# Earlier splits of gate weights, more gate products in the first slots, and gate tiles stored by ScalarE's queue

## The chip, the cores and the metric

One core of one Trainium2 chip. The metric is the device time of one execution of the kernel in microseconds (us), the median of several runs; smaller is better.

## The reference, cut to what matters

One layer over 2048 tokens of 1024 channels. One input projection feeds three token mixers (pooling, forgetting attention, a state-space layer); each is gated, lifted to 1024 channels, weighted by a per-channel sigmoid gate and summed; then an output projection and a layer norm.

```python
z = jnp.einsum('bsd,de->bse', x, w_in) + b_in
(za, ga, zq, zk, zv, zf, gb, zc, gc, zg) = jnp.split(z, IN_SPLITS, axis=-1)
...
# fox_attention, per head h of 8 (64 wide), for blocks of 128 queries:
scores = jnp.einsum('bqhd,bkhd->bhqk', qi, k) * scale
bias = jnp.transpose(fqi, (0, 2, 1))[..., None] - fk[:, :, None, :]
logits = jnp.where(mask[None, None], scores + bias, -jnp.inf)
p = jax.nn.softmax(logits, axis=-1)
return jnp.einsum('bhqk,bkhd->bqhd', p, v)
...
gates = jax.nn.sigmoid(zg.astype(jnp.float32)).reshape(b, s, N_BRANCHES, D_MODEL)
merged = (gates[:, :, 0] * (y_a @ w_up_a) + gates[:, :, 1] * (y_b @ w_up_b) + gates[:, :, 2] * (y_c @ w_up_c))
out = jnp.einsum('bsd,de->bse', merged, w_out)
return layer_norm(DEEPNORM_ALPHA * x + out, ln_g, ln_b)
```

The last 3072 of the projected columns, zg (24 tiles of 128), are the logits of the merge gates. Only merging needs them, so the kernel computes them inside the attention.

## The kernel before, in words

Three stages follow one another: `stage_project` (to about 598 us of the span), `stage_attend` (to about 1615 us) and `stage_merge`. The change touches `stage_attend` and its planner `fill_plan` (L1255).

**The attention of a head** goes over 16 tiles of 128 queries, t = 0 to 15, with t + 1 blocks of 128 keys each. For every t:

- TensorE (`queries`) forms the logits into five PSUM banks, in pieces of 512 keys.
- VectorE (`logits`, L1704) adds the forget bias, writes `s_sb` and takes the row's negated maximum (L1718).
- ScalarE (`weights_of`, L1620) takes the exponential of the row.
- The row is cut into chunks of 8 key blocks: one chunk up to t = 7, two from t = 8, so 24 chunks in a head. ScalarE writes a chunk's high half as float16 (`high_halves`, `p_hi`, L1628), VectorE its low half (`p_lo`, L1779).
- SP's queue turns each half by a transposing transfer (`transposes`, L1461 and L1467: `turn_hi`, `turn_lo`); ScalarE and VectorE copy the results into `pt_hi` (`high_turned`, L1633) and `pt_lo` (`low_turned`, L1724). `p_hi`, `p_lo`, `turn_hi`, `turn_lo` have two buffers each, used by turns of chunks.
- For each pair of tiles p TensorE forms the values (`values`, L1838) from `pt_hi` and `pt_lo`, in slot t = 2p + 3 (p = 7 after the last slot). ScalarE then copies half of the result (`low_rows`, `o_low`, L1591).

The program order of ScalarE in slot t is: exponential of t; `gates(t-1)`; `p_hi` of the first chunk of t; on odd t from 3 `low_rows`; `split_w`; `pt_hi` of the first chunk of t-1; `p_hi` of the second chunk; `pt_hi` of the second chunk of t-1. VectorE in slot t has the logits of t+1, `p_lo`, on odd t the output, `split_w`, `pt_lo` of t-1.

**The gate products** fill what TensorE has over. In each head 6 gate tiles j of 128 columns are made for one half of the tokens (heads 0 to 3 the upper half, heads 4 to 7, "phase 1", the other; at the turn between them x is loaded and split again). A tile is two pieces (c = 0, 1) of 512 tokens, a piece is 24 matmuls (L1868), so a head has 12 pieces and 288 matmuls. `fill_plan` writes out by hand how many stand in each slot: "start", 0 to 15 (after the queries of t+1 and the values of the slot), "end" (after slot 15) and "tail" (after the last values). "start" stands before the first queries in heads 0 to 3 and behind them in heads 4 to 7. `ends[s]` lists the pieces that end in slot s; `gates(s)` passes them through a tanh into `g_out[c]` (L1580), and after c = 1 ScalarE's queue issues the load of the weights of tile j+2 (L1388).

**The weights of a tile** lie twice (j % 2). A loaded tile is split into `w_hi` by ScalarE (L1571) and `w_lo` by VectorE (L1688), and TensorE waits for both. `fill_plan` puts the split of tile j+2 into slot s + 3 (s + 2 from s = 12, "end" past 15), where s is the slot in which tile j's second piece ends; tile 1 is split at the head's start. By the planner's arithmetic:

```
                   start    0    1    2    3    4    5    6    7    8    9   10   11   12   13   14   15  end tail
matmuls before        14    8   10   10   11   12   13   13   14   15   15   16   17   18   18   20   20   30   14
piece that ends                  0         1         2         3    4         5    6         7    8    9   10   11
split of tile          1                                  2                   3              4         5    6
```

(The first piece of tile 2 begins with matmul 96, of tile 3 with 144, of tile 4 with 192, of tile 5 with 240.) Read off the plan: tile 2 is split in slot 6 and begins in slot 7; tile 3 is split in slot 10 and begins in slot 10; tile 4 is split and begins in slot 13; tile 5 is split and begins in slot 15; tile 6, the next head's first, is split in "end".

**The store of a gate tile** `gateT<-g_out` (256 KB, L1453) is issued by SP, between the transposing transfers of the high and the low half of the slot's first chunk.

At the end of a head POOL loads the next head's keys and queries once the last queries are formed (L1490, L1491), the bias row, and the values; ScalarE and VectorE split the keys and queries (`split_kq`, L1598 to L1600, L1747, L1750).

Of the kernel before, what the change touches and what calls it, by code (L numbers as in the profile page):

```python
# [26 lines left out]
P = 128  # L27
# [3 lines left out]
HALF = S // 2  # L31
BANK = 512
NCH = HALF // BANK
WINDOWS = (2, 4, 8, 16)
HEADS = 8
# [1219 lines left out]
def fill_plan():  # L1255

    per_piece = 3 * KT  # L1260
    total = G_TILES * NCH * per_piece
    slots = ["start", *range(Q_TILES), "end", "tail"]
    counts = {"start": FILL_START, "end": FILL_END, "tail": FILL_TAIL}
    rest = total - sum(counts.values())

    def share(t):

        return rest * (FILL_BASE * t + t * (t - 1) // 2) // (FILL_BASE * Q_TILES + Q_TILES * (Q_TILES - 1) // 2)

    for t in range(Q_TILES):  # L1270
        counts[t] = share(t + 1) - share(t)
    ends, splits, done = {s: [] for s in slots}, {s: [] for s in slots}, 0
    splits["head"] = [1]
    for n, s in enumerate(slots):
        before, done = done, done + counts[s]
        for piece in range(before // per_piece, done // per_piece):
            ends[s].append(piece)
            if piece % NCH == NCH - 1 and piece // NCH + 2 <= G_TILES:
                at = s + (3 if s < 12 else 2)
                splits[at if at < Q_TILES else "end"].append(piece // NCH + 2)  # L1280
    assert done == total
    return counts, ends, splits
# [4 lines left out]
G_TILES = T_GATE // PHASE_HEADS  # L1287
FILL_START, FILL_END, FILL_TAIL, FILL_BASE = 14, 30, 14, 12
S_PIECES = sum(-(-(t + 1) // 4) for t in range(Q_TILES))
# [20 lines left out]
def stage_attend(nc, io, scr, kept, ident, mask, x_hi, x_lo, x_raw, gw_hi, gw_lo, gw_raw):  # L1310
# [4 lines left out]
    with ExitStack() as ctx:  # L1315
# [77 lines left out]
        def _(sp):  # L1393
# [43 lines left out]

            def body(phase, at, in_phase, last=False, turn=False):
                now = (1 - phase) * HALF

                def gate_pieces(slot):
                    for piece in fill_ends[slot]:
                        j, c = divmod(piece, NCH)
                        if turn and j == G_TILES - 1:
                            load_x(c)
                        if last and j == G_TILES - 1:
                            if c == 0:
                                sp.wait_ge(x_lo_used, 2 * NCH * T_GATE - NCH + 1)
                                load_wo(sp, kept, io["w_out"], 0)
                            else:  # L1450
                                continue
                        sp.wait_ge(g_ready, at(G_TILES * NCH, piece + NCH + 1))
                        sp.dma_start(scr["gateT"][bass.ds(in_phase(G_TILES * P, j * P), P), now + c * BANK:now + (c + 1) * BANK],  # L1453
                                     g_out[c][:]).then_inc(g_stored[c], 16)

# [23 lines left out]
            with sp.Fori(0, PHASE_HEADS - 1) as i:  # L1479
                body(0, lambda k, c: i * k + c, lambda k, c: i * k + c)  # L1480
            body(0, lambda k, c: (PHASE_HEADS - 1) * k + c, lambda k, c: (PHASE_HEADS - 1) * k + c, turn=True)
            with sp.Fori(0, PHASE_HEADS - 1) as i:
                body(1, lambda k, c: i * k + (c + PHASE_HEADS * k), lambda k, c: i * k + c)
            body(1, lambda k, c: (HEADS - 1) * k + c, lambda k, c: (PHASE_HEADS - 1) * k + c, last=True)

# [69 lines left out]
        def phases(eng, begin, body):  # L1555


            begin()
            with eng.Fori(0, PHASE_HEADS - 1) as i:
                body(lambda k, c: i * k + c, lambda k, c: i * k + c)  # L1560
            body(lambda k, c: (PHASE_HEADS - 1) * k + c, lambda k, c: (PHASE_HEADS - 1) * k + c, turn=True)
            with eng.Fori(0, PHASE_HEADS - 1) as i:
                body(lambda k, c: i * k + (c + PHASE_HEADS * k), lambda k, c: i * k + c)
            body(lambda k, c: (HEADS - 1) * k + c, lambda k, c: (PHASE_HEADS - 1) * k + c, last=True)

        @block.scalar
        def _(act):
# [5 lines left out]
            def gates(at, in_phase, slot, last=False, turn=False):  # L1573
                for piece in fill_ends[slot]:
# [7 lines left out]
                    if c == NCH - 1 and not (last and j + 2 >= G_TILES):  # L1582
                        if turn and j + 2 >= G_TILES:
                            load_w(act, (T_HALF + j + 2 - G_TILES) * P, j % 2)
                        else:
                            load_w(act, in_phase(G_TILES * P, (T_HALF + j + 2) * P), j % 2)

            def low_rows(at, p):
# [26 lines left out]

            def body(at, in_phase, last=False, turn=False):
                def weights_of(t):
# [21 lines left out]
                for part in chunks(0):  # L1639
                    high_halves(0, *part)  # L1640
                gates(at, in_phase, "start", last, turn)
                for t in range(1, Q_TILES):
                    weights_of(t)
                    gates(at, in_phase, t - 1, last, turn)
                    before = chunks(t - 1)
                    for i, part in enumerate(chunks(t)):
                        high_halves(t, *part)
                        if i == 0:
                            if t % 2 and t >= 3:
                                low_rows(at, (t - 3) // 2)  # L1650
                            for j in splits(t, last):
                                split_w(at, j)
                        if i < len(before):
                            high_turned(t - 1, *before[i])
                gates(at, in_phase, Q_TILES - 1, last, turn)
                for part in chunks(Q_TILES - 1):
                    high_turned(Q_TILES - 1, *part)
                if last:
                    act.wait_ge(p_low, HEADS * CHUNKS_HEAD + 2)
# [9 lines left out]
                if last:  # L1669
                    for g in range(YG):  # L1670
                        act.wait_ge(kept.prod, g + 1)
                        act.activation(group(kept.y_hi, g), kept.mix[g][:], ACT.Copy).then_inc(kept.y_high, 1)
                low_rows(at, 7)
                if last:
                    high_wu(EARLY_SPLIT - 1)
                if turn:
                    high_x(0)
                gates(at, in_phase, "tail", last, turn)
                if turn:
                    high_x(1)  # L1680
# [4 lines left out]
        def _(dve):  # L1685
# [79 lines left out]

            def body(at, in_phase, last=False, turn=False):
                dve.wait_ge(f_loaded, at(16, 16))
# [3 lines left out]
                for t in range(Q_TILES):  # L1771
                    if t + 1 < Q_TILES:
                        logits(at, t + 1)
                    before = chunks(t - 1) if t else []
                    for i, (n, b0, nb) in enumerate(chunks(t)):
# [5 lines left out]
                        if i == 0:  # L1781
                            if t % 2 and t >= 3:
                                output(at, (t - 3) // 2, last)
                            for j in splits(t, last):
                                split_w(at, j)
                        if i < len(before):
# [678 lines left out]
```

## Time and profile before

| | |
|---|---|
| three runs | 2002.78 us median (1995.27 to 2010.6) |
| the profiled execution | 1986.59 us |
| its span, first to last instruction | 1985.0 us |
| TensorE / VectorE / ScalarE / GpSimd busy | 91% / 62% / 42% / 23% of the span |
| mean granted TensorE clock | 0.962 |
| from the first queries of head 0 to the last gate matmul | 602.5 to 1608.1 us |

The span starts with the first instruction; 1.6 us of the profiled execution lie around it. Times in the rows are counted from the span's start. An engine that idles is not by that the bound: what counts is the wait that ends last.

### The profile page before, as it was taken

The numbers are of one execution on the slowest core, as the hardware profiler recorded it, in microseconds if no ns is written. First come the engines' busy times: TensorE is split into PE (matmuls) and PEld (weight loads), VectorE is DVE, ScalarE is ACT, GpSimd is POOL, SyncE is SP. The second block draws the span as 40 slices with busy tenths as digits, with TensorE's granted clock in tenths as the row PEclk, the third lists the DMA queues.
The fourth block names the chain that finished last, engine by engine and source line by source line (L and its number), as shares of the span: only waits on it lengthen the run. The fifth ranks groups of instructions, "written<-read, shape, count | busy, mean of one in ns | idle before, by whom it ended". The sixth has DMA issues, their size and how long they took to land. (4 is left out here: it accounts for less than half of the span.)

```text
span 1985.0 us, 30017 instructions
## 1 busy us (share of the span) xinstructions
PE 1805.1 (91%) x9469; PEld 1542.0 (78%) x9469; DVE 1223.3 (62%) x2485; ACT 842.4 (42%) x1184; POOL 455.8 (23%) x586
## 2 busy tenths in 40 slices
PE   9999999999998879789798797888988889999998
PEld 7987887988877767677576575776767778999997
DVE  4557234854257647567475684665756669777666
ACT  3122122211227746567465675565665743121111
POOL 2919910695000000000000001000001002322332
PEclk9999999999999989999999898999999999999999
DMA  7222355223256876867769678677688797566642
GB/s 226 96 86 85 101 181 150 86 99 120 89 150 150 165 159 150 193 150 150 174 145 199 195 151 169 154 165 173 143 185 181 158 280 257 172 192 176 190 127 91
DMA packets 408628, 310.65 MB, mean 156 GB/s; under 512 B 304377, under 2 KB 354105, under 8 KB 405177
## 3 DMA queue, kind: packets, MB, share of 16 engines
q1 hardware_dynamic: 383952, 219.33, 44.0%
q0 software_dynamic: 15152, 63.06, 12.0%
q10 hardware_dynamic: 9424, 27.11, 4.8%
q8 instruction: 41, 0.67, 0.2%
q14 instruction: 59, 0.48, 0.1%
HBM read 164.05 MB, written 73.47 MB: 120 GB/s over the span
## 5 line engine op out<-in xcount | busy, mean ns | idle before, releaser
L1868 PE MATMUL g_ps<-x_lo,w_hi 128*128 128x512 f32 x768 | 230.9, 430 | 95.3 <-DVE w_lo L1688 91.4
L1868 PE MATMUL g_ps<-x_hi,w_hi 128*128 128x512 f32 x768 | 310.4, 404 | 0.0
L1868 PE MATMUL g_ps<-x_hi,w_lo 128*128 128x512 f32 x768 | 308.7, 402 | 0.0
L1868 PEld LDWEIGHTS g_ps<-x_lo,w_hi 128*128 128x128 f32 x768 | 154.7, 207 | 138.3 <-issue 92.8
L1779 DVE SCALAR_TENSOR_TENSOR p_lo<-s_sb,p_hi 128x1024 f16<-128x1024 f32 (+2 forms) x192 | 175.1, 912 | 115.2 <-DMA turn_lo<-p_lo 97.1
L1511 POOL DMA_DIRECT2D mixT<-y_out x63 | 40.1, 636 | 852.5 <-DVE y_out L1733 698.7
L1628 ACT ACTIVATE p_hi<-s_sb 128x1024 f16<-128x1024 f32 (+2 forms) x192 | 154.0, 802 | 132.8 <-DMA turn_hi<-p_hi 123.1
L1704 DVE CUSTOM_DVE_ANT_0 s_sb<-s_ps,f_row 128x512 f32<-128x512 f32 (+3 forms) x288 | 160.7, 599 | 79.7 <-PE s_ps L1821 78.0
L1633 ACT ACTIVATE pt_hi<-turn_hi 128x1024 fp32r<-128x1024 f16 (+2 forms) x192 | 153.2, 798 | 87.8 <-DMA turn_hi<-p_hi 87.6
L1724 DVE TENSOR_SCALAR pt_lo<-turn_lo 128x1024 fp32r<-128x1024 f16 (+2 forms) x192 | 117.6, 613 | 106.9 <-DMA turn_lo<-p_lo 106.5
L1620 ACT ACTIVATE s_sb<-s_sb,neg_max 128x128 f32<-128x128 f32 (+15 forms) x128 | 153.2, 1197 | 58.4 <-DVE neg_max L1718 57.6
L1868 PEld LDWEIGHTS g_ps<-x_hi,w_lo 128*128 128x128 f32 x768 | 149.2, 194 | 30.8
L1868 PEld LDWEIGHTS g_ps<-x_hi,w_hi 128*128 128x128 f32 x768 | 149.3, 194 | 30.3
L904 PE MATMUL tile_ps<-x_hi,w_hi 128*128 128x512 f32 x528 | 164.5, 393 | 0.0
L904 PE MATMUL tile_ps<-x_hi,w_lo 128*128 128x512 f32 x528 | 162.7, 389 | 0.0
L904 PE MATMUL tile_ps<-x_lo,w_hi 128*128 128x512 f32 x528 | 162.6, 389 | 0.0
L2292 PE MATMUL u_ps<-y_hi,wu_hi 128*128 128x256 f32 x512 | 144.8, 283 | 8.2 <-PEq L1315 6.7
L2292 PE MATMUL u_ps<-y_lo,wu_hi 128*128 128x256 f32 x512 | 144.9, 283 | 0.0
L2292 PE MATMUL u_ps<-y_hi,wu_lo 128*128 128x256 f32 x512 | 144.4, 282 | 0.0
L375 ACT ACTIVATE w_hi<-w_lo_raw 128x1024 fp32r<-128x1024 f32 x39 | 41.3, 1058 | 195.1 <-DMA w_lo_raw<-in_w_tiles 195.1
L1838 PE MATMUL o_ps<-pt_hi,v_st 128*128 128x256 f32 x576 | 80.2, 285 | 47.9 <-ACT pt_hi L1633 47.9
L1820 PE MATMUL s_ps<-k_hh,q_st 128*128 128x512 f32 (+2 forms) x320 | 120.1, 376 | 3.9 <-DVE q_st L1750 2.7
(333 smaller groups left out, 3808.8 us busy)
## 6 DMA issues: line engine op xcount, KB each, us to landing
gateT<-g_out SPq DMA_DIRECT2D x96, 256.0 KB, 3.3
gate<-gateT SPq DMA_DIRECT2D x62, 384.0 KB, 4.9
w_lo_raw<-in_w_tiles ACTq DMA_DIRECT2D x46, 512.0 KB, 4.0
w_lo_raw<-in_w_tiles SPq DMA_DIRECT2D x41, 512.0 KB, 3.5
x_lo_raw<-in_xT SPq DMA_DIRECT2D x20, 512.0 KB, 7.8
vS<-v_out SPq DMA_DIRECT2D x32, 256.0 KB, 2.0
silT<-zout SPq DMA_DIRECT2D x16, 512.0 KB, 2.6
qkvT<-zout SPq DMA_DIRECT2D x16, 512.0 KB, 3.4
```

The costliest lines, as they stand in the source:

```text
L375: act.activation(w_hi[par][:], w_raw[par][:], ACT.Copy).then_inc(w_split_hi, 1)
L904: last = pe.matmul(tile_ps[par][:, c * BANK:(c + 1) * BANK], w[par][:, k, :], x[:, k, c * BANK:(c + 1) * BANK], start=(k == 0 and j == 0), ...
L1620: act.activation(row, row, ACT.Exp, bias=neg_max[t % 2][:], accum_out=row_sum[:, t:t + 1]).then_inc(p_ready, 1)
L1628: act.activation(p_hi[n % 2][:, 0:nb * P], s_sb[t % 2][:, b0 * P:(b0 + nb) * P], ACT.Copy, scale=HALVES).then_inc(p_high, 1)
L1633: act.activation(pt_hi[:, b0:b0 + nb, (t % 2) * P:(t % 2 + 1) * P], turn_hi[n % 2][:, 0:nb, :], ACT.Copy, scale=1.0 / HALVES).then_inc(t_h ...
L1704: return dve.tensor_tensor_reduce(s_sb[t % 2][:, k0 + a:k0 + b], s_ps[n % S_BANKS][:, a:b], f, 1.0, -3e38, ALU.subtract, ALU.max, mx[t % 2 ...
L1724: dve.tensor_scalar(pt_lo[:, b0:b0 + nb, (t % 2) * P:(t % 2 + 1) * P], turn_lo[n % 2][:, 0:nb, :], 1.0 / HALVES, None, ALU.mult).then_inc( ...
L1779: dve.scalar_tensor_tensor(p_lo[n % 2][:, 0:nb * P], s_sb[t % 2][:, b0 * P:(b0 + nb) * P], HALVES, p_hi[n % 2][:, 0:nb * P], ALU.mult, ALU ...
L1820: pe.matmul(ps, q_st[:, t * P:(t + 1) * P], k_hh[:, k0:k0 + keys], start=True, stop=False)
L1838: mm = pe.matmul(o_ps[:, 0, q], v_st[:, k, :], pt[:, k, q], start=(k == 0 and j == 0), stop=(k == last_key and j == 1))
L1868: mm = pe.matmul(g_ps[c][:], w[j % 2][:, k, :], x[:, k, c * BANK:(c + 1) * BANK], start=(r == 0), stop=(r == 3 * KT - 1))
L2292: mm = pe.matmul(u_ps[d % 2][:, n, :], w, y[:, k, :], start=(k == k0 and j == 0), stop=(k == k1 - 1 and j == 2))
```

## The change

- `fill_plan`: the split of tile j+2 comes in slot s + 2 everywhere. The number of matmuls by slot is set anew: 16 in "start", 8 more in each of slots 0, 1 and 2, 30 in "end", 6 in "tail", the rest over the slots as before.
- ScalarE and VectorE have `split_w` at another place in a slot: ScalarE ahead of the exponential of t, VectorE behind the logits of t+1 and ahead of `p_lo`.
- The stores of the gate tiles leave SP's queue. ScalarE issues them (`store_gates`), behind the `p_hi` of the slot's first chunk, after a wait for `g_ready`. SP keeps the loads of x at the turn and of the output weights at the end.

By the planner's arithmetic, after:

```
                   start    0    1    2    3    4    5    6    7    8    9   10   11   12   13   14   15  end tail
matmuls after         16   16   16   18   10   11   12   12   13   13   15   15   15   17   16   18   19   30    6
piece that ends             0    1         2         3         4         5         6    7         8    9   10   11
split of tile          1                   2                   3                   4              5         6
```

(Tile 2 begins in slot 5, tile 3 in slot 9, tile 4 in slot 12, tile 5 in slot 15.)

```diff
@@ fill_plan
-    rest = total - sum(counts.values())
+    rest = total - sum(counts.values()) - sum(FILL_FIRST.values())
...
     for t in range(Q_TILES):
-        counts[t] = share(t + 1) - share(t)
+        counts[t] = share(t + 1) - share(t) + FILL_FIRST.get(t, 0)
...
-                at = s + (3 if s < 12 else 2)
+                at = s + 2
...
-FILL_START, FILL_END, FILL_TAIL, FILL_BASE = 14, 30, 14, 12
+FILL_START, FILL_END, FILL_TAIL, FILL_BASE = 16, 30, 6, 12
+FILL_FIRST = {0: 8, 1: 8, 2: 8}
@@ sync: gate_pieces
                                 load_wo(sp, kept, io["w_out"], 0)
-                            else:
-                                continue
-                        sp.wait_ge(g_ready, at(G_TILES * NCH, piece + NCH + 1))
-                        sp.dma_start(scr["gateT"][bass.ds(in_phase(G_TILES * P, j * P), P), now + c * BANK:now + (c + 1) * BANK],
-                                     g_out[c][:]).then_inc(g_stored[c], 16)
@@ scalar
+            def store_gates(phase, at, in_phase, slot, last=False):
+                now = (1 - phase) * HALF
+                for piece in fill_ends[slot]:
+                    j, c = divmod(piece, NCH)
+                    if last and j == G_TILES - 1 and c:
+                        continue
+                    act.wait_ge(g_ready, at(G_TILES * NCH, piece + NCH + 1))
+                    act.dma_start(scr["gateT"][bass.ds(in_phase(G_TILES * P, j * P), P), now + c * BANK:now + (c + 1) * BANK],
+                                  g_out[c][:]).then_inc(g_stored[c], 16)
...
                 gates(at, in_phase, "start", last, turn)
+                store_gates(phase, at, in_phase, "start", last)
                 for t in range(1, Q_TILES):
+                    for j in splits(t, last):
+                        split_w(at, j)
                     weights_of(t)
                     gates(at, in_phase, t - 1, last, turn)
                     before = chunks(t - 1)
                     for i, part in enumerate(chunks(t)):
                         high_halves(t, *part)
                         if i == 0:
+                            store_gates(phase, at, in_phase, t - 1, last)
                             if t % 2 and t >= 3:
                                 low_rows(at, (t - 3) // 2)
-                            for j in splits(t, last):
-                                split_w(at, j)
...
+                store_gates(phase, at, in_phase, Q_TILES - 1, last)
...
                 low_rows(at, 7)
+                store_gates(phase, at, in_phase, "end", last)
...
                 gates(at, in_phase, "tail", last, turn)
+                store_gates(phase, at, in_phase, "tail", last)
@@ vector: body
                     if t + 1 < Q_TILES:
                         logits(at, t + 1)
+                    for j in splits(t, last):
+                        split_w(at, j)
...
                             if t % 2 and t >= 3:
                                 output(at, (t - 3) // 2, last)
-                            for j in splits(t, last):
-                                split_w(at, j)
```

## Rows read from the trace of the kernel before

**Rows 1.** The page, parts 1 and 5: engines, and groups of instructions.

```profile
PE 1805.1 (91%) x9469; PEld 1542.0 (78%) x9469; DVE 1223.3 (62%) x2485; ACT 842.4 (42%) x1184; POOL 455.8 (23%) x586
...
L1868 PE MATMUL g_ps<-x_lo,w_hi 128*128 128x512 f32 x768 | 230.9, 430 | 95.3 <-DVE w_lo L1688 91.4
```

**Rows 2.** Windows, one for each head: busy us of the engines, granted clock, DMA share, GB/s.

```profile
851.30:977.70 126.40, 106.82 (x514) 88.96 (x513) 79.29 (x203) 77.08 (x109) 10.16 (x15) 0.93 0.73 162
...
sum 1005.60, PE 853.12 PEld 712.78 DVE 639.03 ACT 625.71 POOL 73.44; mean PE 106.64 PEld 89.10 DVE 79.88 ACT 78.21 POOL 9.18
```

**Rows 3.** Waits of the whole span: who waited for what, us, times, longest.

```profile
ACT p_hi L1628 <- DMA turn_hi<-p_hi: 123.1, 52, 13.4
DVE pt_lo L1724 <- DMA turn_lo<-p_lo: 106.5, 52, 8.6
DVE p_lo L1779 <- DMA turn_lo<-p_lo: 97.1, 25, 15.8
ACT pt_hi L1633 <- DMA turn_hi<-p_hi: 87.6, 30, 10.4
ACT o_low L1591 <- PE o_ps L1838: 64.2, 46, 3.7
```

**Rows 4.** Timeline of TensorE, head 2, slot 3, and head 7; idle time before in brackets.

```profile
865.45 0.68 PE L1838 MATMUL o_ps<-pt_hi,v_st 128*128 128x256 f32 x2 [5.60 <-ACT pt_hi L1633]
...
1593.13 1.98 PE L1868 MATMUL g_ps<-x_lo,w_hi 128*128 128x512 f32 x8
```

**Rows 5.** Timeline of ScalarE, head 2, slots 2 to 6.

```profile
863.04 0.60 ACT L1620 ACTIVATE s_sb<-s_sb,neg_max 128x384 f32<-128x384 f32 x1
...
865.22 0.71 ACT L1620 ACTIVATE s_sb<-s_sb,neg_max 128x512 f32<-128x512 f32 x1
...
870.29 0.69 ACT L1580 ACTIVATE g_out<-g_ps,g_bias 128x512 f32<-128x512 f32 x1 [1.18 <-PE g_ps L1868]
...
873.89 0.94 ACT L1620 ACTIVATE s_sb<-s_sb,neg_max 128x768 f32<-128x768 f32 x1 [1.51 <-DVE neg_max L1718]
```

**Rows 6.** Timeline of ScalarE, head 2, slots 10 and 11.

```profile
903.19 1.06 ACT L1628 ACTIVATE p_hi<-s_sb 128x1024 f16<-128x1024 f32 x1 [2.67 <-DMA turn_hi<-p_hi]
904.16 1.04 ACT L1571 ACTIVATE w_hi<-w_lo_raw 128x1024 fp32r<-128x1024 f32 x1
905.10 1.04 ACT L1633 ACTIVATE pt_hi<-turn_hi 128x1024 fp32r<-128x1024 f16 x1
...
910.77 1.06 ACT L1628 ACTIVATE p_hi<-s_sb 128x1024 f16<-128x1024 f32 x1 [1.64 <-DMA turn_hi<-p_hi]
914.52 0.38 ACT L1591 ACTIVATE o_low<-o_ps 64x256 f32<-64x256 f32 x1 [2.70 <-PE o_ps L1838]
```

**Rows 7.** Timeline of SP's queue, head 2, slots 11 and 14.

```profile
906.22 1.23 SPq L1461 DMA_TRANSPOSE turn_hi<-p_hi  x1
915.93 1.23 SPq L1461 DMA_TRANSPOSE turn_hi<-p_hi  x1
...
940.60 9.01 SPq L1467 DMA_TRANSPOSE turn_lo<-p_lo  x1
```

**Rows 8.** One line's loads (L1388) and one line's stores (L1453): ns min/median/max; landing.

```profile
L1388 ACTq DMA_DIRECT2D w_lo_raw<-in_w_tiles x46: 334/349/376, 616.4 to 1575.8; - x46
...
DMA to landing us min/median/max: 3.7/4.0/6.1
...
L1453 SPq DMA_DIRECT2D gateT<-g_out x95: 332/377/981, 613.6 to 1611.4; - x95
```

**Rows 9.** The page, part 6: issues, KB, median us to landing.

```profile
turn_hi<-p_hi SPq DMA_TRANSPOSE x192, 3.1
turn_lo<-p_lo SPq DMA_TRANSPOSE x192, 3.1
```

**Rows 10.** Head 2 cut where the granted clock changes; and ScalarE's last split of keys.

```profile
863.90:870.70 6.80, 4.60 (x12) 3.74 (x13) 4.94 (x18) 4.58 (x11) 0.55 (x1) 0.50 0.42 103
...
966.33 1.90 ACT L1598 ACTIVATE k_hh<-k_ll 128x2048 fp32r<-128x2048 f32 x1
```

More of the change, by code:

```diff
@@ L1436, in load_first_block, with body @@
                                  ).then_inc(kept.free_loaded, 16)
-            def body(phase, at, in_phase, last=False, turn=False):
-                now = (1 - phase) * HALF
+            def body(at, last=False, turn=False):
                 def gate_pieces(slot):
@@ L1479, in _ @@
             with sp.Fori(0, PHASE_HEADS - 1) as i:
-                body(0, lambda k, c: i * k + c, lambda k, c: i * k + c)
-            body(0, lambda k, c: (PHASE_HEADS - 1) * k + c, lambda k, c: (PHASE_HEADS - 1) * k + c, turn=True)
+                body(lambda k, c: i * k + c)
+            body(lambda k, c: (PHASE_HEADS - 1) * k + c, turn=True)
             with sp.Fori(0, PHASE_HEADS - 1) as i:
-                body(1, lambda k, c: i * k + (c + PHASE_HEADS * k), lambda k, c: i * k + c)
-            body(1, lambda k, c: (HEADS - 1) * k + c, lambda k, c: (PHASE_HEADS - 1) * k + c, last=True)
+                body(lambda k, c: i * k + (c + PHASE_HEADS * k))
+            body(lambda k, c: (HEADS - 1) * k + c, last=True)
         @block.gpsimd
@@ L1559, in phases @@
             with eng.Fori(0, PHASE_HEADS - 1) as i:
-                body(lambda k, c: i * k + c, lambda k, c: i * k + c)
-            body(lambda k, c: (PHASE_HEADS - 1) * k + c, lambda k, c: (PHASE_HEADS - 1) * k + c, turn=True)
+                body(0, lambda k, c: i * k + c, lambda k, c: i * k + c)
+            body(0, lambda k, c: (PHASE_HEADS - 1) * k + c, lambda k, c: (PHASE_HEADS - 1) * k + c, turn=True)
             with eng.Fori(0, PHASE_HEADS - 1) as i:
-                body(lambda k, c: i * k + (c + PHASE_HEADS * k), lambda k, c: i * k + c)
-            body(lambda k, c: (HEADS - 1) * k + c, lambda k, c: (PHASE_HEADS - 1) * k + c, last=True)
+                body(1, lambda k, c: i * k + (c + PHASE_HEADS * k), lambda k, c: i * k + c)
+            body(1, lambda k, c: (HEADS - 1) * k + c, lambda k, c: (PHASE_HEADS - 1) * k + c, last=True)
         @block.scalar
@@ L1614, in high_x, with body @@
                     act.activation(x_hi[:, k, cols], x_raw[:, k, cols], ACT.Copy).then_inc(x2_hi, 1)
-            def body(at, in_phase, last=False, turn=False):
+            def body(phase, at, in_phase, last=False, turn=False):
                 def weights_of(t):
@@ L1764, in low_x, with body @@
                                       ALU.subtract).then_inc(x2_split, 1)
-            def body(at, in_phase, last=False, turn=False):
+            def body(phase, at, in_phase, last=False, turn=False):
                 dve.wait_ge(f_loaded, at(16, 16))
```

## The prediction

> **What bounds the kernel now.** I read the page first: TensorE is busy 91% of the span, and its largest idle time, 91.4 us, stands before the gate products and ends with `w_lo` [rows 1]. That is the wait which the change goes for. Then I cut the attention into its eight heads: 1005.6 us in all, 125.7 a head, of which TensorE is busy 106.6, ScalarE 78.2, VectorE 79.9, with the DMA engines at about 0.73 [rows 2]. So TensorE idles 19 us a head, and 91.4 / 8 = 11.4 of it by `w_lo`. Then the table of waits: ScalarE waits for turned high halves 123.1 + 87.6 = 210.7 us, 26 a head, and 64.2 us (8.0 a head) for `o_ps` of TensorE [rows 3]. With 78 of work that is 112 of ScalarE's 126 us: the softmax (exponential, halves, turning, copying back) is nearly closed, and TensorE has some slack against it. So I ask which of TensorE's stalls reach the softmax, not how long they are.
>
> They reach it in one place that the timeline shows. In slot 11 of head 2 ScalarE has written `p_hi` at 911.8 and then stands 2.70 us at `o_low`, as TensorE, held up by `w_lo` of tile 3, is late with the values; only then comes `pt_hi`, and SP, whose next turn reuses that buffer, issues at 915.93, 9.7 us after the one before [rows 6, 7]. The split of tile 3 itself, 1.04 us, stood a slot earlier between `p_hi` and `pt_hi`, in the same loop [rows 6]. The loop of a late slot is: `p_hi`, (`o_low`), (split), `pt_hi`, turn, landing, next `p_hi`.
>
> **The change part by part**, each as us saved a head; eight heads.
>
> *The sooner splits on TensorE.* Tiles 3, 4 and 5 were split in the slot in which they begin; now two, one and one slots before. I expect nearly all of the 11.4 us of `w_lo` to go as a wait. The longest part of it was in slot 15 and "end", where TensorE afterwards waits for the last `pt_hi` anyway; what is late next there is that landing, so this part is worth 0. The parts before slots 11 and 13 reach ScalarE: 2.70 measured in slot 11 [rows 6], and slot 13 at the mean of such waits, 64.2 / 46 = 1.4 [rows 3]: 4.1. Bounds: 0 (the landings pace the loop and the wait only moves) and 8.0 (all of `o_low`). I take **4.0**.
>
> *The split out of the loop.* Three splits of 1.04 us stood between `p_hi` and `pt_hi`. Ahead of the exponential they lie beside the landing that `p_hi` waits for anyway: 2.67 and 1.64 us idle there in slots 10 and 11 [rows 6]. Bounds 0 and 3.1; I take **2.0**, since the second is already less than two splits wide.
>
> *The wait that is added.* ScalarE now stands at the load of a tile with the exponential of the slot, `p_hi` and all turns queued behind it, and VectorE's `p_lo` behind the same split. The load of tile 2 can be issued at slot 2, some 863.3 in head 2 (behind its exponential at 863.04), and a load lands 3.7 to 6.1 us after issue, median 4.0 [rows 5, 8]. The exponential of slot 3 began at 865.22; now it can't before 863.3 + 4.0 + 1.04 = 868.3, **3.1 later**. Against it: slot 4 waited 1.18 us for the product of piece 1, and slot 5 waited 1.51 us for a maximum, since TensorE was late with the queries of 5 [rows 5]. Both go, 2.7, and the load of tile 3 (issued in slot 6, wanted in slot 7, some 4 us on) has about its 4.0. The two nearly cancel: I take **0** for slots 0 to 6, bounds -5.5 (a load of 6.1, and 0.4 more at tile 3) and +2.3 (half of TensorE's 4.60 us of work in the slow stretch below).
>
> *More products early.* TensorE stood 5.60 us before the first values [rows 4]; 24 more products fill 5.4 of it, at 0.226 us each (8 in a row take 1.98 us, of which the last, some 0.40, overlaps nothing: 1.58 / 7) [rows 4]. The queries of slot 5 come no sooner by that alone, as the products stand ahead of them; but behind this idle time the granted clock was 0.50 (1.2 of 2.4 GHz) for 6.80 us [rows 10], which may not come, and slots 4 to 8 hold 61 products for 67, so 1.4 us less ahead of their queries. Bounds 0 and 1.4 beside the 2.3 named above; I take **1.0**.
>
> *The stores.* 12 a head, 0.377 us each to issue [rows 8], leave SP (4.5 us a head between two turns) and come to ScalarE's queue, behind `p_hi`. ScalarE's sequencer issued a load while its engine worked, and a `p_hi` of 1.06 us covers 0.377 and its waits; the wait for `g_ready` is met, since the tanh came before `p_hi`. [...] Cover gone, it costs 4.5; all of SP's time on the path would give 4.5. I take **0**.
>
> *The end of the head.* "tail" is 8 products shorter (1.8 us), but the next queries need the keys split, 1.90 us on ScalarE right behind the last `pt_hi` (966.33) and more behind it [rows 10]; TensorE would only wait there. **0**, bounds -0.5 and +1.8.
>
> *Contention.* The same transfers in a head 5% shorter: the DMA engines go from 0.73 to about 0.77, and landings grow. I take **-0.7**; bounds -3 and 0.
>
> Sum: 4.0 + 2.0 + 0 + 1.0 + 0 + 0 - 0.7 = 6.3 a head, times 8 = 50 us. The profiled execution took 1986.6 us (span 1985.0 and 1.6 around it), so 1936 us, a ratio of 0.975. It is 0.8% below the median of the runs, 2002.8; 0.975 of that is **1952 us**. Projection and merging aren't touched.
>
> A page's rule bears on the stores. The trace first: where a slot has a store it stands right ahead of a `turn_lo` in SP's queue and never right ahead of a `turn_hi` of the same slot, yet both land after a median of 3.1 us [rows 9], so nothing but issue time is seen. The Trainium skill (DMA: Bandwidth & Descriptors, Queues, rings and completion order) says that each DMA engine takes turns, packet by packet, between the queue rows that have work; by that a turn would no longer stand behind the store's bytes. By the row the sum stays at 50; by the rule it would be that of the fourth rival.
>
> **The rivals.**
>
> 1. *Slower: ScalarE held by the loads.* Place: `split_w` ahead of the exponential in slots 3 and 7. It decides if the loop is paced by landings, so that the 4.0, 2.0 and 1.0 don't come, and the load lands later than the last `pt_hi` of the slot before. Price a head: 3.1 to 5.2 in slot 3, up to 1.4 in slot 7, and 1.04 each for the splits of slots 11 and 14: 6.6 at the low end. 8 x 6.6 = 53: 2055 us. For it: the distances of rows 5 and 8. Against: ScalarE idled there for TensorE and VectorE too.
> 2. *Nothing: the turns pace the head.* 26 us of 126 are landings [rows 3], and SP's 9.01 us [rows 7] stays. `o_low`'s wait becomes one for `turn_hi`. Gain 0 to 1 a head: 1995 to 2003, say 1999 us. Against: SP's gap of 9.7 us in slot 11, where everything had landed.
> 3. *All of it.* TensorE sets the head, and its 91.4 us and 8 x 5.4 of the first hole come back whole: 135 us, 1867 us. For it: 91% busy. Against: 112 of 126 us are closed on ScalarE.
> 4. *The stores' bytes.* 256 KB at the head's 162 GB/s [rows 2] are 1.6 us, some 6 of the 12 stores stand in slots with two chunks; VectorE waits 106.5 + 97.1 us for low halves [rows 3]. At half of 9.6 a head, 38 us more: 1914 us. Against: the medians of rows 9.
>
> **How the numbers follow.** Chances: forecast 0.54, rival 1 0.12, rival 2 0.15, rival 3 0.10, rival 4 0.09. The forecast's own range is 3 to 10 us a head, 1923 to 1979. To hold 8 in 10 I reach up to most of rival 2, 1996, and down past rival 4 to 1908, where the bounds of the costs (8.0 of `o_low`, 3.1, 1.4) add up to 12 a head. A measurement of this kernel can tell about 1% from no change. Faster by over 1%: forecast, rivals 3 and 4 and a little of 2, 0.75; slower: rival 1, 0.12; the rest, 0.13, within.
>
> **What would show it.** In the profile after, `w_lo`'s 91.4 us before the products fall below 20; `o_low`'s 64.2 below 40; the 5.60 us before the first values are gone; TensorE's idle time now ends with `pt_hi`, above all before the last values of a head. A new wait of ScalarE appears, `w_hi` for `w_lo_raw`, 1 to 4 us once or twice a head. The windows of the heads fall from 125.7 to about 119. I am wrong if that new wait is over 40 us in all, if ScalarE's waits for `turn_hi` grow by as much as `o_low` falls, or if `turn_lo` lands clearly sooner than `turn_hi`.

## The result, and the profile after

The changed kernel takes 1975.47 us (median of 3 runs, 1974.98 to 1981.25) against 2002.78: a ratio of 0.9876, 95% interval [0.9835, 0.9916]. Measured again beside the experiments it is 0.9912 [0.9876, 0.9948]. The forecast was 1952 us, 0.975: the direction was right, but the gain is 27 us by the medians (25 by the ratio) and 18 in the second measurement, about half of the 50 forecast or less. Ratios compare executions in the fast state alone; one of the six of e10 below took 6199 us and is left out of its ratio. The profiled execution took 1974.98 us, close to the median of its kernel, while that of the kernel before was 0.8% below its own; so the two traces show only half of the gain.

The page, parts 1 and 5, for rows 1; the waits, for rows 3:

```profile
PE 1804.7 (91%) x9469; PEld 1549.8 (79%) x9469; DVE 1215.1 (62%) x2485; ACT 841.2 (43%) x1184; POOL 450.4 (23%) x586
...
L1877 PE MATMUL g_ps<-x_lo,w_hi 128*128 128x512 f32 x768 | 211.0, 399 | 7.9 <-DVE w_lo L1697 3.7
```

```profile
DVE pt_lo L1733 <- DMA turn_lo<-p_lo: 141.0, 48, 13.1
ACT p_hi L1632 <- DMA turn_hi<-p_hi: 127.7, 48, 8.6
ACT pt_hi L1637 <- DMA turn_hi<-p_hi: 123.9, 30, 10.0
PE o_ps L1847 <- ACT pt_hi L1637: 95.3, 32, 11.0
...
DVE p_lo L1790 <- DMA turn_lo<-p_lo: 56.7, 28, 14.9
...
PE o_ps L1847 <- DVE pt_lo L1733: 40.3, 11, 8.6
...
ACT w_hi L1565 <- DMA w_lo_raw<-in_w_tiles: 21.1, 10, 2.7
...
ACT o_low L1595 <- PE o_ps L1847: 14.3, 13, 2.9
```

Before the change TensorE's waits for the values were these:

```profile
PE o_ps L1838 <- ACT pt_hi L1633: 47.9, 15, 8.1
...
PE o_ps L1838 <- DVE pt_lo L1724: 9.3, 11, 2.8
```

The wait for `w_lo` went from 91.4 to 3.7 us and ScalarE's for `o_ps` from 64.2 to 14.3. But TensorE now stands 95.3 + 40.3 us before the values, where it stood 47.9 + 9.3, and ScalarE waits 127.7 + 123.9 = 251.6 us for turned high halves, where it waited 210.7. One stall was exchanged for another: TensorE is busy 106.6 us a head as before.

Windows by head, head 2 and the sum, for rows 2:

```profile
858.70:985.30 126.60, 107.73 (x515) 91.12 (x514) 78.76 (x203) 77.30 (x109) 8.90 (x15) 0.92 0.79 162
...
sum 995.20, PE 852.54 PEld 720.76 DVE 632.67 ACT 624.09 POOL 67.09; mean PE 106.57 PEld 90.10 DVE 79.08 ACT 78.01 POOL 8.39
```

124.4 us a head for 125.7. Where that comes from is seen from the starts of the 16 exponentials of each head in ScalarE's timeline. "exp 0-3" is the time from the start of exponential 0 to that of exponential 3; the last three columns go from the start of exponential 15 to the end of the last `pt_hi`, on to TensorE's next queries, and on to the next exponential 0. Us, mean of the eight heads (seven for the last but one column), one profiled execution each; the other kernels are those of the experiments below:

```
                              exp 0-3  3-5   5-9   9-15  15 to last pt_hi  to next queries  to exp 0
before                           10.7  8.8  18.3   47.8              26.2              9.3       4.7
the change                       16.1  6.3  18.9   44.2              26.1              9.2       4.0
the change again (e0)            15.8  6.3  19.0   45.6              25.6              9.3       3.9
splits alone (e1)                10.0 10.1  17.6   45.1              27.5             10.9       3.5
plan of products alone (e2)      12.5  7.9  18.6   47.3              30.5              9.9       4.4
stores alone (e3)                11.2  8.5  18.7   47.1              28.4              9.7       3.7
without early products (e4)      12.1  8.9  19.3   45.5              24.6              9.8       3.8
first splits later (e8)          13.4  8.0  18.1   44.6              27.5              9.2       4.0
inverse sums once (e10)          12.8  5.5  19.0   44.5              25.5              9.2       3.9
e10 without early products (e11)  8.9  9.8  17.9   43.6              27.3              9.6       3.6
before, inverse sums once (e12)   8.7  9.0  17.8   47.5              29.1              9.1       5.1
e10 and e8 together (e13)        10.0  8.1  18.1   44.6              28.3              9.3       3.9
keys held (e15)                  16.0  6.0  19.5   42.7              32.9              9.2       4.1
```

How far such columns repeat is seen from "before" beside "stores alone", whose time is the same, and from the two traces of the change: the first three agree within 0.5 us, the fourth within 1.4, the fifth only within some 3 (26.2 and 28.4, and 29.1 in e12). The late slots (9 to 15) gave 3.6 us a head, 2.2 in the second trace of the change, in the loop of rows 6 but less than forecast. Slots 0 to 3 took back 5.4 and slots 3 to 5 returned 2.5. The timeline of ScalarE in slots 1 to 3 of head 2 shows how (rows 5 are the same place before):

```profile
864.97 0.40 ACT L1632 ACTIVATE p_hi<-s_sb 128x256 f16<-128x256 f32 x1
865.26 0.34 ACTq L1589 DMA_DIRECT2D gateT<-g_out  x1
...
866.79 0.60 ACT L1624 ACTIVATE s_sb<-s_sb,neg_max 128x384 f32<-128x384 f32 x1
...
867.30 1.74 ACTq L1389 DMA_DIRECT2D w_lo_raw<-in_w_tiles  x1
...
869.31 0.53 ACT L1632 ACTIVATE p_hi<-s_sb 128x384 f16<-128x384 f32 x1 [1.25 <-issue]
869.53 0.53 ACTq L1589 DMA_DIRECT2D gateT<-g_out  x1
875.61 0.42 ACT L1637 ACTIVATE pt_hi<-turn_hi 128x256 fp32r<-128x256 f16 x1 [5.78 <-DMA turn_hi<-p_hi]
875.93 1.04 ACT L1565 ACTIVATE w_hi<-w_lo_raw 128x1024 fp32r<-128x1024 f32 x1
876.88 0.70 ACT L1624 ACTIVATE s_sb<-s_sb,neg_max 128x512 f32<-128x512 f32 x1
```

The exponential of slot 3 starts 10.1 us after that of slot 2, where it was 2.2 [rows 5]. 5.78 us of it is a turned half that lands late, then comes the split, 1.04. SP's and POOL's queues in the same stretch:

```profile
862.03 1.11 SPq L1455 DMA_TRANSPOSE turn_hi<-p_hi  x1
864.42 4.22 SPq L1461 DMA_TRANSPOSE turn_lo<-p_lo  x1
868.83 1.68 SPq L1455 DMA_TRANSPOSE turn_hi<-p_hi  x1
```

```profile
857.02 1.21 POOL L1488 DMA_DIRECT2D v_st<-vS  x1 [0.60 <-issue]
862.61 0.79 POOL L1513 DMA_DIRECT2D invT<-y_out  x1 [4.38 <-DMA mixT<-y_out]
```

The turn of slot 1, issued at 868.83, landed only at 875.6. Issued shortly before or beside it were the store of the head's inverse sums (512 KB, `invT`), two gate stores and the load of tile 2; the early products had drawn the last three there. One issue of a turn took 4.22 us. In slot 7, the other place of the forecast's added wait, the load was issued at 888.02 and the split waited for it:

```profile
892.62 1.06 ACT L1565 ACTIVATE w_hi<-w_lo_raw 128x1024 fp32r<-128x1024 f32 x1 [2.28 <-DMA w_lo_raw<-in_w_tiles]
```

### The profile page after: what moved, and what is told of

The parts are those of the page before. It is cut to its first block and busy times, and to the rows that moved or that the text cites. A ratio compares the mean times of both kernels' runs of the same rounds, so it can differ in the third digit from the quotient of the medians.

```text
span 1973.4 us, 29959 instructions
## 1 busy us (share of the span) xinstructions
PE 1804.7 (91%) x9469; PEld 1549.8 (79%) x9469; DVE 1215.1 (62%) x2485; ACT 841.2 (43%) x1184; POOL 450.4 (23%) x586
## 5 line engine op out<-in xcount | busy, mean ns | idle before, releaser
L1790 DVE SCALAR_TENSOR_TENSOR p_lo<-s_sb,p_hi 128x1024 f16<-128x1024 f32 (+2 forms) x192 | 175.0, 911 | 137.8 <-ACT p_hi L1632 64.2
L1505 POOL DMA_DIRECT2D mixT<-y_out x63 | 33.7, 534 | 868.7 <-DVE y_out L1742 713.7
L1877 PE MATMUL g_ps<-x_lo,w_hi 128*128 128x512 f32 x768 | 211.0, 399 | 7.9 <-DVE w_lo L1697 3.7
L1632 ACT ACTIVATE p_hi<-s_sb 128x1024 f16<-128x1024 f32 (+2 forms) x192 | 154.1, 803 | 146.3 <-DMA turn_hi<-p_hi 127.7
L1637 ACT ACTIVATE pt_hi<-turn_hi 128x1024 fp32r<-128x1024 f16 (+2 forms) x192 | 153.4, 799 | 124.8 <-DMA turn_hi<-p_hi 123.9
L1847 PE MATMUL o_ps<-pt_hi,v_st 128*128 128x256 f32 x576 | 94.6, 318 | 95.5 <-ACT pt_hi L1637 95.3
L1877 PEld LDWEIGHTS g_ps<-x_lo,w_hi 128*128 128x128 f32 x768 | 145.8, 192 | 40.5 <-ACT g_out L1574 6.3
L1713 DVE CUSTOM_DVE_ANT_0 s_sb<-s_ps,f_row 128x512 f32<-128x512 f32 (+3 forms) x288 | 159.5, 595 | 26.1 <-PE s_ps L1830 25.6
L1847 PEld LDWEIGHTS o_ps<-pt_hi,v_st 128*128 128x128 f32 x576 | 88.3, 226 | 105.9 <-issue 94.2
L1847 PE MATMUL o_ps<-pt_lo,v_st 128*128 128x256 f32 x576 | 94.1, 317 | 40.4 <-DVE pt_lo L1733 40.3
```

Source lines behind the costliest of these rows:

```text
L1505: pool.dma_start(scr["mixT"][bass.ds(row, HD), p * 2 * P:(p + 1) * 2 * P], y_out[p % 2]).then_inc(y_stored, 16)
L1632: act.activation(p_hi[n % 2][:, 0:nb * P], s_sb[t % 2][:, b0 * P:(b0 + nb) * P], ACT.Copy, scale=HALVES).then_inc(p_high, 1)
L1637: act.activation(pt_hi[:, b0:b0 + nb, (t % 2) * P:(t % 2 + 1) * P], turn_hi[n % 2][:, 0:nb, :], ACT.Copy, scale=1.0 / HALVES).then_inc(t_h ...
L1713: return dve.tensor_tensor_reduce(s_sb[t % 2][:, k0 + a:k0 + b], s_ps[n % S_BANKS][:, a:b], f, 1.0, -3e38, ALU.subtract, ALU.max, mx[t % 2 ...
L1790: dve.scalar_tensor_tensor(p_lo[n % 2][:, 0:nb * P], s_sb[t % 2][:, b0 * P:(b0 + nb) * P], HALVES, p_hi[n % 2][:, 0:nb * P], ALU.mult, ALU ...
L1847: mm = pe.matmul(o_ps[:, 0, q], v_st[:, k, :], pt[:, k, q], start=(k == 0 and j == 0), stop=(k == last_key and j == 1))
```

## The experiments

Each group of runs had its own chip, and each ratio is against the kernel before on the same chip: e0 to e3 on one, e4 to e7, e8 to e11, e12 to e15, and e16 and e17 on four others. Differences between groups are therefore less sure than those within one.

**The change in its three parts.** Each alone, on the kernel before: (e1) `at = s + 2` and the new places of `split_w`; (e2) the constants

```diff
-FILL_START, FILL_END, FILL_TAIL, FILL_BASE = 14, 30, 14, 12
+FILL_START, FILL_END, FILL_TAIL, FILL_BASE = 16, 30, 6, 12
+FILL_FIRST = {0: 8, 1: 8, 2: 8}
```

(e3) `store_gates` on ScalarE in place of SP's stores; and the change again.

> Only the splits are moved (rule s + 2, and their new place in the slot). Theory A (the gain is the splits', and what ate it is the gate traffic drawn into slots 0 to 3 by the early products): slots 0 to 3 as before (exponential 0 to exponential 3 about 10.7 us a head), slots 9 to 15 shorter by 3 to 4 us a head, ratio to before 0.975 to 0.985, so at least as fast as the whole change. Theory B (ScalarE held at the split by the load of its weights, wherever it is): a new wait of w_hi for its load of over 20 us and slots 3 to 7 longer by 2 us a head, ratio 0.99 to 1.00.

> Only the numbers of products by slot are changed; tile 2 is then split in slot 4, tile 3 in 8, tile 4 in 12, tile 5 in 14, at the old place, and SP issues the stores. Theory A: slots 0 to 3 longer by 3 to 5 us a head, as the stores of pieces 0 and 1 and the load of tile 2 meet the head's start loads, and the later waits for w_lo fall by half: ratio 0.99 to 1.00. Theory B: slots 0 to 3 longer by less than 1 us, since no split stands there: ratio 0.98 or below.

> Only the stores are moved to ScalarE's queue, the plan and the splits are those of before. Theory A: their bytes are the same, pieces 0 and 1 end where they did: ratio 0.997 to 1.003. Theory B says the same. If the stores' place in the queues mattered (the rule of turns between queue rows), turn_lo would land sooner than 3.1 us and the ratio would be 0.98 to 0.99.

> The changed kernel once more, on the chip of the other runs, as their common mark: ratio 0.984 to 0.992; slots 0 to 3 longer by 5.4 us a head than before, slots 9 to 15 shorter by 3.7.

Measured: splits alone 0.9860 [0.9817, 0.9903]; plan alone 1.0112 [1.0073, 1.0151], slower, which no theory had; stores alone 1.0012 [0.9976, 1.0048]. So the splits carry at least the whole gain. The three multiply to 0.998, and together they measure 0.988 and 0.991: the plan harms less once the splits are sooner. For e1, slots 0 to 3 are as before; slots 9 to 15 are 2.7 us shorter, a little less than theory A said. For e2, slots 0 to 3 are 1.8 us longer, where theory A said 3 to 5 and theory B less than 1.

Why the plan alone is slower is seen in part at the other end of the head. Its waits of TensorE and ScalarE:

```profile
PE o_ps L1839 <- DVE pt_lo L1725: 95.7, 15, 16.0
...
ACT o_low L1592 <- PE o_ps L1839: 87.6, 42, 6.5
```

TensorE has 11 more products behind it when it forms the last queries, but it stands less on the way (3.2 us a head between exponentials 0 and 12, for 8.6 before) and forms them sooner against the softmax. POOL issues the next head's keys and queries (2 MB) on the last queries. Read from the timelines of SP and POOL, means of seven heads: before, it does so 5.9 us after SP's issue of the high half of chunk 18; here 4.3. The low half of chunk 19 is just behind them and lands 22.7 us after that mark instead of 9.3, and the values of slot 15 wait for it. In the change these are 4.2 and 17.0 us, and TensorE's wait for `pt_lo` is 40.3 us where it was 9.3. The splits alone have much the same, 4.4 and 17.4, and gain all the same; and no run holds the keys back in e2. So that this late half is what makes e2 slower is argued, not shown.

One more thing differs. From the first queries to the last gate product the mean granted clock of TensorE was 0.930 before, 0.919 in the change, 0.900 in e2 and 0.945 in e10 below; for nearly the same 4091 to 4093 matmuls TensorE was busy 853, 853, 863 and 834 us. TensorE thus ran at the lower of its two levels for more of e2 and for less of e10. No run separates this from the stalls: how much of either difference it carries, as a cause or only as their consequence, stays open.

**Without the early products; splits and stores.** e4 is the change with

```diff
-FILL_FIRST = {0: 8, 1: 8, 2: 8}
+FILL_FIRST = {}
```

and e5 the change with the old constants of the plan.

> The change without its 8 more products in each of slots 0, 1 and 2 (16 in start and 6 in tail stay). Piece 1 then ends in slot 3 again. Theory A (early products draw the stores of pieces 0 and 1 and the load of tile 2 onto the head's start loads): slots 0 to 3 fall from 16 to 10 or 11 us a head, w_hi's new wait for its load falls below 17, and the ratio is 0.977 to 0.985, below both the change and the splits alone (0.986), since the shorter tail gives 1 us a head at the head's end. Theory B (the early products are good, something else of the plan ate the gain): 0.99 or more, as the hole before the first values is back.

> Splits and stores of the change with the old numbers of products. Theory A: as the splits alone, ratio 0.982 to 0.990. If the stores on ScalarE's queue cost something once the splits are sooner, it is over 0.990.

e4: 0.9853 [0.9805, 0.9901], `w_hi`'s wait for its load 14.0 us, slots 0 to 3 12.1 us; e5: 0.9844 [0.9796, 0.9892]. The direction is that of theory A, the size smaller: the early products cost 0 to 0.6%, which the intervals don't separate from nothing, and the shorter tail showed nothing beyond the splits' 0.986.

**Which of the transfers is in the way.** e6 and e7 load 1 of 16 tiles of the next head's values, from the second head on; 15/16 of 1 MB is left out, so these two kernels compute something else:

```diff
-                pool.dma_start(v_st[:].bitcast(F32), v_rows[:, :, bass.ds(column, 2 * HD)]).then_inc(v_loaded, 16)
+                tiles_of_v = slice(0, Q_TILES if first else 1)
+                pool.dma_start(v_st[:, tiles_of_v].bitcast(F32), v_rows[:, tiles_of_v, bass.ds(column, 2 * HD)]).then_inc(v_loaded, 16)
```

> The change with 1/16 of the load of the next head's values left out of 16/16: only its first 128 rows are loaded from the second head on (15/16 of the 1 MB left out, the rest of the values stays that of head 0). Theory A: turn_hi of chunk 1 lands in 3 to 4 us instead of 5.0 to 6.4, and slots 0 to 3 fall by 2 us a head or more: 16 us or more below the change. Theory B: slots 0 to 3 fall by less than 1 us.

> The light load of values (15/16 left out) with the early products taken out too. Theory A: here slots 0 to 3 fall by less than with the early products, so that the distance between the two kernels shrinks to 3 us a head or less in these slots, from 5.

A miss: 0.9911 [0.9873, 0.9949] with the early products (the change beside it had 0.9912), 0.9876 [0.9822, 0.9930] without (e4 beside it 0.9853). Slots 0 to 3 stayed at 15.7 and 12.1 us. The values' load is not it.

e10 and e11 take away the other transfer. A head's inverse sums are the same for its 64 channels, yet they were stored 64 times. Here they are stored once and spread when loaded:

```diff
-    return scr["invT"][bass.ds(head_row, HD), tile0 * P:(tile0 + tiles) * P].rearrange("c (t q) -> t c q", q=P)
+    return scr["invT"][bass.ds(head_row, 1), tile0 * P:(tile0 + tiles) * P].rearrange("c (t q) -> t c q", q=P)
...
-    return inv_row.unsqueeze(1).broadcast_to([inv_row.shape[0], HD, P])
+    return inv_row.unsqueeze(1)
...
-        k = slice(2 * half, 2 * half + 2)
-        eng.dma_start(kept.y_lo[:, 2 + 2 * half:4 + 2 * half].bitcast(F32),
-                      rows[:, k, bass.ds(b * BLOCK, BLOCK)]).then_inc(kept.mix_loaded[1], 16)
+        eng.dma_start(kept.y_lo[half * HD:(half + 1) * HD, 2:6].bitcast(F32),
+                      rows[half * HD:half * HD + 1, :, bass.ds(b * BLOCK, BLOCK)].broadcast_to([HD, 4, BLOCK])
+                      ).then_inc(kept.mix_loaded[1], 16)
```

> The change, and each head's inverse sums are stored once (8 KB) and spread over the head's 64 channels when they are loaded, in place of a store of 512 KB in pieces of 512 bytes at the head's start. Theory A: turn_hi of chunks 0 and 1 lands in 3 us instead of 4.5 and 6.4, slots 0 to 3 fall by 3 to 5 us a head, ratio 0.968 to 0.980. Theory C: slots 0 to 3 fall by less than 1.5 us a head, ratio 0.983 or more.

> The same edit of the inverse sums without the early products. Theory A: a smaller gain than with them, slots 0 to 3 fall by 1 to 3 us, and the change with early products is then at least as fast as this one. Theory C: as far from the change as before, 0.5% below it.

Measured: 0.9715 [0.9667, 0.9764] and 0.9724 [0.9684, 0.9763], the largest step of the study. The list of DMA issues (KB, median us to landing), the change first, then e10:

```profile
invT<-y_out POOLq DMA_DIRECT2D x7, 512.0 KB, 8.6
```

```profile
invT<-y_out POOLq DMA_DIRECT2D x7, 8.0 KB, 4.5
```

SP's queue of e10 in the stretch shown above, and its waits:

```profile
863.82 1.11 SPq L1461 DMA_TRANSPOSE turn_lo<-p_lo  x1
865.12 1.21 SPq L1455 DMA_TRANSPOSE turn_hi<-p_hi  x1
```

```profile
ACT p_hi L1632 <- DMA turn_hi<-p_hi: 131.8, 39, 14.1
...
ACT pt_hi L1637 <- DMA turn_hi<-p_hi: 79.7, 24, 7.0
...
ACT w_hi L1565 <- DMA w_lo_raw<-in_w_tiles: 36.0, 16, 4.3
```

In head 2 the issue of `turn_lo` takes 1.11 us for 4.22 (1.4 for 3.2 as the mean of eight heads), the high half of chunk 1 lands in 2.9 us for 6.4 (means; 5.0 in the second trace of the change), and ScalarE waits 79.7 us before `pt_hi` for 123.9. With the turns on time, ScalarE waits longer for the load of its weights: 36.0 us for 21.1. The gain is in the attention: merging, whose load the edit also touches, took 368.6 us for 369.8. Bytes and number of pieces fell together, so these runs don't say which of the two was in the way.

**The wait for the load.** e8 is the change, e9 the change without early products, e13 is e10, each with the splits of tiles 2 and 3 one slot later:

```diff
-                at = s + 2
+                at = s + (3 if s < 6 else 2)
```

> The change with the splits of tiles 2 and 3 one slot later (slots 4 and 8 for 3 and 7); the rest of it stays. Theory C (ScalarE stands at the load of its weights in slots 3 and 7, with the exponential behind it): the spacing of the exponentials 2 to 3 falls from 8.9 to 5 or 6 us and 6 to 7 from 7.2 to 5, the wait of w_hi for its load from 21 us to under 8, and the ratio is 0.975 to 0.984. Theory A (the store of the inverse sums and the gate traffic meet in the first slots): 2 to 3 falls by 1 to 2 us at most, ratio 0.986 to 0.990.

> Without the early products and with the first splits a slot later (tile 2 in slot 6, a slot before it begins). Theory C: hardly another time than without the early products alone (0.985), since the load had two slots there already: 0.980 to 0.988. Theory A says the same.

e8: 0.9854 [0.9803, 0.9905]. Spacing 2 to 3 fell from 8.9 to 5.0 us and 6 to 7 from 7.2 to 4.3, the wait from 21.1 to 2.3 us, as theory C said; but 3 to 4 and 7 to 8 grew by 1.9 and 2.3, so slots 0 to 9 gained 1.7 us a head of the 6.8, and the ratio stopped short of C's range. e9: 0.9849 [0.9814, 0.9883], as both said.

**Is it the change that meets the store, and do the causes add?** e12 is the kernel before with the edit of e10; e15 holds the key loads, e14 is e13 with that hold:

```diff
                         pool.wait_ge(s_full, at(S_PIECES, S_PIECES))
+                        n = chunks_to(Q_TILES - 3) - 1
+                        pool.wait_ge(lo_turned[n % 2], at(CHUNKS_HEAD * 8, 16 * (n // 2) + (turned + 16)))
                         load_kq(row + HD)
```

> The kernel before with the inverse sums stored once a head. If the store of 512 KB costs the same whatever the gate plan, this gains as much as it did on the change (1.7 to 2%): ratio 0.980 to 0.985. If its harm is mainly that it meets the gate traffic of the early products (theory A in full), it gains less than half of that here: ratio 0.991 or more.

> The change, the inverse sums stored once, and the splits of tiles 2 and 3 a slot later. Theory C's price with the burst gone: the wait of w_hi for its load (36 us there) falls below 12, slots 0 to 3 fall from 12.8 to 10 or 11 and slots 5 to 9 by 1: ratio 0.963 to 0.970. If the wait is paid elsewhere anyway: 0.970 to 0.974.

> As the run above, and POOL issues the key and query loads only once the low half of chunk 19 has landed. If the key loads' place costs what the traces suggest (4 us a head of TensorE's waits for pt_lo): 0.4 to 1% below the run above. If the 2 MB cost the same wherever they stand: the same within 0.3%.

> The change with the key and query loads held until the low half of chunk 19 has landed. Key theory: that half lands 8 to 10 us after the issue of the high half of chunk 18 (17.0 in the change, 9.3 before), TensorE's waits for pt_lo fall from 40 to under 15 us, ratio 0.980 to 0.986. Rival (the 2 MB of keys cost the same wherever they stand, since chunk 20 and on are hit instead): ratio 0.987 to 0.992.

e12: 0.9847 [0.9806, 0.9888], some 31 us or 3.8 a head. The store costs the kernel before nearly what it costs the changed one (2.0 us a head in slots 0 to 3 there, 3.3 here), so theory A in full falls: the store is a burden of its own, and what the change adds to it is some 1.3 us a head, within the intervals of the ratios. Where the rest of e12's gain lies its trace can't say: the profiled execution, 1986.89 us, was the slowest of its six. e13: 0.9691 [0.9648, 0.9733], the lowest ratio of the study, in the upper half of its range, but not apart from e10's 0.9715 (medians 1944.97 and 1943.84 us).

e15 did to the wait what was expected and to the time the opposite. The low half of chunk 19 lands 8.1 us after the mark, and:

```profile
PE o_ps L1849 <- ACT pt_hi L1639: 111.3, 35, 10.9
...
PEld o_ps L1849 <- DVE pt_lo L1735: 10.9, 11, 2.3
```

but the high halves of chunks 21 and 23 land after 13.1 us each (means of eight heads; 3.5 and 8.7 in the change), the stretch behind the last exponential grows from 26.1 to 32.9 us, and the ratio is 1.0056 [1.0022, 1.0090]. e14 says the same: 0.9885 [0.9840, 0.9930], 2% above e13 where 0.4 to 1% below or no difference was expected. So moving the keys' 2 MB later, as was done here, made it worse: in these two traces they hold up the turns behind them, and the stretch behind the last exponential, with less work left to cover it, pays. Whether sooner or in smaller parts is better wasn't tried.

**What the plan and the queue are worth once the store is gone.** e16 is e13 without the early products; e17 is the kernel before with the splits of e1 and the edit of e10.

> Inverse sums stored once, first splits a slot later, no early products. If the early products fill nothing that sets the time: 0.967 to 0.974, within 0.3% of the same kernel with them (0.9691). If they pay once the burst is gone: 0.974 or more.

> The kernel before with the splits of the change and the inverse sums stored once; plan of products and queue of the stores as before. The two gains add: 0.986 x 0.985 = 0.971, range 0.967 to 0.975. If plan or queue carry a part: 0.976 or more.

0.9737 [0.9689, 0.9786] and 0.9734 [0.9680, 0.9787]: the two gains add without plan and queue (0.971 was expected), and the early products may be worth some 0.5% there (0.9691 for 0.9737), which the intervals don't separate from nothing.

## Why the prediction was right or wrong

*Sooner splits.* Right in place, too large in size. 91.4 us of waits for `w_lo` became 3.7 and those for `o_low` 64.2 became 14.3. The steps said 4.0 + 2.0 us in the late slots; 3.6 and 2.2 were measured there in the two traces of the change, 2.7 for the splits alone. The term was read as the sum of the stalls in the loop; that part of each only moved to the next landing is likely, as ScalarE's waits before `pt_hi` grew, but was not tried by itself.

*The wait that is added, with the first slots at 0.* This is the step that failed. Slots 0 to 5 lost 2.9 us a head (22.4 for 19.5) and slots 5 to 9 0.6. What I set against it came nearly as said: slots 3 to 5 gave back 2.5 for 2.7. It was the delay that was too small. The exponential of slot 3 was to come 3.1 later; the spacing of exponentials 2 to 3 grew by 6.2 (8.9 for 2.7). The part of the load and the split was priced about rightly: e8 takes 3.9 off that spacing, though only 1.7 off slots 0 to 9 in all. The other part had no place in the sum: ahead of the split stands the `pt_hi` of the slot before, and its turned half lands late beside the store of the inverse sums. Taking that store away (e10) takes 3.3 off the same spacing, and both edits together (e13) 6.0. At tile 3 the load did not have "about its 4.0": the spacing of exponentials 6 to 7 grew from 4.4 to 7.2.

*Contention at -0.7.* This is the term in which that part was missing. I spread it over the head by the mean share of 0.73, where it stands in two bursts. The early products put two gate stores and a weight load beside the store of the inverse sums, and TensorE, running ahead, put the key loads ahead of chunk 19. What the first meeting adds in time is some 1.3 us a head (3.3 for 2.0, e10 and e12); for the second only waits are shown, as the end of the head took 26.1 us for 26.2. Over all, the turns landed after a median of 3.6 and 3.9 us, for 3.1. ScalarE's waits for turned high halves grew by 40.9 us, 5.1 a head, nearly as much as `o_low` fell (49.9). That is nearly the sign that I had named for being wrong, and it is rival 2 within the forecast: a part of the gain went that way. Of the other signs the waits for `w_lo` and `o_low` and the new one (21.1 us) came as forecast, but the heads took 124.4 us and not 119.

*More products early, at +1.0.* No gain is shown, and with the plan alone the kernel is 1.1% slower. The 5.60 us before the first values were to be gone and are only smaller (3.9 in head 2). Beside the sooner splits the early products cost 0 to 0.6%, and once the store is gone they may gain a little (e16); the sign of the term by itself stays open.

*Stores at 0; end of the head at 0.* Nothing in the runs speaks against them: 1.0012 for the queue alone, and 9.2 us for 9.3 in the stretch to the next queries.

*The rivals.* The fourth falls. In e3, whose stores alone left SP's queue, the list of issues (from which rows 9 are too) reads:

```profile
gateT<-g_out ACTq DMA_DIRECT2D x95, 256.0 KB, 3.3
...
turn_hi<-p_hi SPq DMA_TRANSPOSE x192, 3.4
turn_lo<-p_lo SPq DMA_TRANSPOSE x192, 3.3
```

The turns land no sooner than the 3.1 us of rows 9. The Trainium skill (DMA: Bandwidth & Descriptors, Queues, rings and completion order) has each DMA engine take turns between the queue rows; no gain from that shows here. The Trainium skill (Trainium Kernel Development and Optimization, Key Constraints) says that issuing from several engines only saves issue time; the ratio of e3 agrees. The first rival named the right place (slots 3 and 7); e8 takes back 1.7 us a head of it. Its 6.6 was called the low end but holds the full 1.4 of slot 7; the low end is 5.2. The third falls: TensorE's waits for `w_lo` fell by 87.7 us and those before the values grew by 78.4, 47.4 for `pt_hi` and 31.0 for `pt_lo`.

## What to carry to other kernels

When a stall of the busiest engine goes, ask stretch by stretch what that engine then arrives at: here it arrived at transfers. A plan that moves products earlier also moves the stores and loads behind them, and the mean share of the DMA engines says nothing on whether they meet a burst. Look for the transfer that needn't be that large: storing 64 equal rows once was worth 1.5% on the kernel before and 2.0% on the changed one, where the whole change was worth 0.9 to 1.2%.

## What the runs showed of the hardware

With a store of 512 KB in flight (by the code in pieces of 512 bytes) beside transposing transfers, the issue of one of them took 4.22 us on SP's queue in head 2, and 1.11 where the store was 8 KB (e10); its neighbour landed after 6.4 us and 2.9 (means of eight heads). Leaving out 15/16 of the 1 MB load of values before it changed nothing that could be measured (0.9911 for 0.9912, e6). ScalarE's queue was held too: one of its loads took 1.74 us to issue, and ScalarE stood 1.25 us behind it. Such issues took 0.33 to 0.38 before [rows 8], and none over 0.42 in e10.

Behind the 2 MB of key and query loads a turn landed late wherever they stood: before, the high half of chunk 20 took 12.0 us (mean of seven heads) where the median turn took 3.1, and 13.0 in the change; with the loads held (e15) it took 4.1, and that of chunk 21 took 14.6 for 3.5 in the change.
